# A hybrid attention and scan layer on eight cores: weight tiles split once, kept in DRAM, and loaded ready split

## What was changed

In block 0 the 20 xbc tiles are loaded raw and split as before, and then `w_hi` and `w_lo` are stored into a DRAM tensor, three loads behind the loading. In blocks 1 to 3 these 20 tiles are loaded from there, in two transfers of 512 KB into both halves of the slot; ScalarE and GpSimd skip them, and TensorE waits for the landing. A slot that was stored is refilled only when its stores have landed. The four xbc tiles that only block 3 has, and all other tiles, are split as before.

```diff
+KEPT = {key[2:]: n for n, key in enumerate(k for k in LOADS if k[0] == "x" and k[1] == 0)}
+def ready_split(l):
+    key = LOADS[l]
+    return key[0] == "x" and key[1] > 0 and key[2:] in KEPT
+SPLITS = [l for l in range(NL) if not ready_split(l)]
+SPLIT = {l: n for n, l in enumerate(SPLITS)}
+LANDED = [sum(2 if ready_split(i) else 1 for i in range(l % SLOTS, l + 1, SLOTS)) for l in range(NL)]
+STORE_LAG = 3
+def stores_of_slot(l):
+    return sum(2 for i in range(l % SLOTS, l + 1, SLOTS) if LOADS[i][0] == "x" and LOADS[i][1] == 0)
...
+        w_parts = nc.dram_tensor("w_parts", [len(KEPT), 2, P, KT * P], F32, kind="Internal").ap()
...
                     s, at = release(l - SLOTS)
                     sp.wait_ge(*s.at(at))
+                    if stores_of_slot(l - SLOTS):
+                        sp.wait_ge(*w_stored[l % SLOTS].at(stores_of_slot(l - SLOTS)))
+                if ready_split(l):
+                    first = LOAD[("x", 0) + LOADS[l][2:]]
+                    sp.wait_ge(*w_stored[first % SLOTS].at(stores_of_slot(first)))
+                    for part, to in enumerate((w_hi, w_lo)):
+                        sp.dma_start(to[:, l % SLOTS, :].bitcast(F32), w_parts[KEPT[LOADS[l][2:]], part]
+                                     ).then_inc(*w_landed[l % SLOTS].done())
+                    return
...
+            def store(l):
+                if l < 0 or LOADS[l][0] != "x" or LOADS[l][1] > 0:
+                    return
+                sp.wait_ge(*lo_ready.at(SPLIT[l] + 1))
+                for part, of in enumerate((w_hi, w_lo)):
+                    sp.dma_start(w_parts[KEPT[LOADS[l][2:]], part], of[:, l % SLOTS, :].bitcast(F32)
+                                 ).then_inc(*w_stored[l % SLOTS].done())
...
             for l in range(1, NL):
+                store(l - STORE_LAG)
                 load(l)
...
             def split_slot(l, n):
-                pe.wait_ge(*lo_ready.at(l + 1))
+                if ready_split(l):
+                    pe.wait_ge(*w_landed[l % SLOTS].at(LANDED[l]))
+                else:
+                    pe.wait_ge(*lo_ready.at(SPLIT[l] + 1))
...
             def split(l):
-                act.wait_ge(*w_landed[l % SLOTS].at(l // SLOTS + 1))
+                if ready_split(l):
+                    return
+                act.wait_ge(*w_landed[l % SLOTS].at(LANDED[l]))
...
             def split(l):
+                if ready_split(l):
+                    return
                 n = width(l)
-                pool.wait_ge(*hi_ready.at(l + 1))
+                pool.wait_ge(*hi_ready.at(SPLIT[l] + 1))
```

More of the change, by code:

```diff
@@ L393, in program @@
         w_landed = [Signal(f"w_landed{n}", 16) for n in range(SLOTS)]
+        w_stored = [Signal(f"w_stored{n}", 16) for n in range(SLOTS)]
         csb_landed = [Signal(f"csb_landed{n}", 16) for n in range(2)]
```

## The computation

```python
def hybrid_layer(x, c, ...):
    shift, scale, gate = jnp.split(jax.nn.silu(c) @ w_ada + b_ada, 3, axis=-1)
    h = standardize(x) * (1.0 + scale) + shift
    q, k, v, g_attn, z, xbc, dt_raw, g_merge = split_columns(h @ w_in, IN_WIDTHS)
    y_attn = sliding_window_sink_attention(rot(q), rot(k), v, sinks) * jax.nn.silu(g_attn)
    # xbc: depthwise causal convolution of width 4, SiLU, then the chunked scan over all 2048 rows
    y_ssd = mamba2_ssd_branch(z, xbc, dt_raw, conv_w, conv_b, dt_bias, a_log, d_skip, norm_w)
    g_a, g_s = jnp.split(jax.nn.sigmoid(g_merge + b_merge), 2, axis=-1)
    out = (g_a * (y_attn @ w_br_attn) + g_s * (y_ssd @ w_br_ssd)) @ w_out
    return standardize(ALPHA * x + gate * out) * ln_g + ln_b
```

## Where the time went without the edit

| | before |
|---|---|
| time, median of 2 runs | 1034.93 us (1031.35 to 1038.52) |
| profiled execution: time; span of the slowest core (core 5) | 1018.6 us; 1017.0 us |
| spans of the other cores | 1011.1 to 1015.8 us |
| TensorE busy | 893.8 us (88%) |
| VectorE busy | 797.6 us (78%) |
| ScalarE busy | 466.2 us (46%) |
| GpSimd busy | 587.6 us (58%) |
| HBM read / written by the core | 115.50 MB / 1.08 MB |
| mean granted TensorE clock, core 5 | 0.958 |

### Its profile

The page is one execution under the profiler, slowest core; times in us unless marked ns, Lnnn a source line. Parts: engine busy times, 40 slices in busy tenths (PEclk is TensorE's granted clock), DMA queues, the critical chain, the costliest instruction groups (busy, mean ns, idle before and its releaser), DMA issues. The chain is left out here.

```text
span 1017.0 us, 13530 instructions; the slowest of 8 cores (1011.1 to 1017.0 us)
## 1 busy us (share of the span) xinstructions
PE 893.8 (88%) x4936; PEld 760.9 (75%) x4936; DVE 797.6 (78%) x1200; ACT 466.2 (46%) x807; POOL 587.6 (58%) x307
## 2 busy tenths in 40 slices
PE   0479989989898989899989899899899988989975
PEld 0357777777687778687778698788688778988975
DVE  5869967898988899987896834977878856888854
ACT  3456644552544553544552345436345254554541
POOL 2646965633555644555644576674665685586552
PEclk9689989998999999999998999999999998999988
DMA  9692211341221252221323453443442453444451
GB/s 278 227 312 83 64 62 47 104 145 63 83 63 47 83 166 63 83 63 47 87 81 104 124 162 107 145 124 92 140 141 86 124 166 89 145 141 125 127 168 59
DMA packets 38610, 117.46 MB, mean 116 GB/s; under 512 B 3440, under 2 KB 12944, under 8 KB 37008
## 3 DMA queue, kind: packets, MB, share of 16 engines
q1 hardware_dynamic: 30176, 112.37, 36.1%
q10 hardware_dynamic: 8368, 4.23, 1.5%
HBM read 115.50 MB, written 1.08 MB: 115 GB/s over the span
## 5 line engine op out<-in xcount | busy, mean ns | idle before, releaser
L1829 POOL TENSOR_TENSOR w_lo<-w_raw,w_hi 128x1024 fp32r<-128x1024 f32 x166 | 407.7, 2463 | 298.3 <-ACT w_hi L883 298.0
L554 PE MATMUL ubank<-h_hi,w_hi 128*128 128x512 f32 (+3 forms) x944 | 348.8, 370 | 0.0
L556 PE MATMUL ubank<-h_hi,w_lo 128*128 128x512 f32 (+3 forms) x944 | 341.4, 362 | 0.0
L555 PE MATMUL ubank<-h_lo,w_hi 128*128 128x512 f32 (+3 forms) x944 | 340.9, 361 | 0.0
L556 PEld LDWEIGHTS ubank<-h_hi,w_lo 128*128 128x128 f32 x944 | 182.1, 193 | 26.8
L555 PEld LDWEIGHTS ubank<-h_lo,w_hi 128*128 128x128 f32 x944 | 183.0, 194 | 24.8 <-issue 0.5
L554 PEld LDWEIGHTS ubank<-h_hi,w_hi 128*128 128x128 f32 x944 | 182.6, 193 | 24.9 <-issue 0.5
L883 ACT ACTIVATE w_hi<-w_raw 128x1024 fp32r<-128x1024 f32 x166 | 173.7, 1052 | 43.0 <-PE ubank L556 35.4
L1390 DVE SCALAR_TENSOR_TENSOR conv<-ubank,prm,conv 128x509 f32<-128x509 f32 (+2 forms) x192 | 143.7, 749 | 21.5 <-ACT hist L1030 15.1
L1025 ACT ACTIVATE conv<-ubank,prm 128x512 f32<-128x512 f32 x64 | 49.4, 772 | 152.9 <-PE ubank L556 152.9
L1419 DVE SCALAR_TENSOR_TENSOR conv<-th,conv 128x512 f32<-128x512 f32 x64 | 101.4, 1585 | 0.0
(11 more groups left out here) (245 smaller groups left out, 1533.3 us busy)
## 6 DMA issues: line engine op xcount, KB each, us to landing
w_raw<-w_tiles SPq DMA_DIRECT2D x166, 512.0 KB, 3.7
ada_w<-w_ada SPq DMA_DIRECT2D x12, 1024.0 KB, 17.2
xn<-x SPq DMA_DIRECT2D x4, 2048.0 KB, 10.7
csb<-cs_dram ACTq DMA_DIRECT2D x8, 512.0 KB, 4.7
res<-x SPq DMA_DIRECT2D x1, 1024.0 KB, 8.1
out<-res SPq DMA_DIRECT2D x2, 512.0 KB, 2.7
w_raw<-w_tiles SPq DMA_DIRECT2D x4, 128.0 KB, 2.2
lng<-ln_g SPq DMA_DIRECT2D x1, 512.0 KB, 5.8
```

The source lines that it names most:

```text
L554: pe.matmul(out_ap, a_hi, m_hi, start=first, stop=False)
L555: pe.matmul(out_ap, a_hi, m_lo, start=False, stop=False)
L556: return pe.matmul(out_ap, a_lo, m_hi, start=False, stop=last)
L1829: pool.tensor_tensor(w_lo[:, l % SLOTS, 0:n], w_raw[:, l % SLOTS, 0:n], w_hi[:, l % SLOTS, 0:n].bitcast(F32), ALU.subtract).then_inc(*lo_r ...
```

## Expected

TensorE was taken to set the time in blocks 1 to 3, losing mostly waits at transposes that VectorE empties. Waits of 18 and 6 us saved, 1 us added, gave -23 us: 1012 us, from 994 to 1032 us.

## On the chip

Change in run time: -3.5%.

| | before | after |
|---|---|---|
| time, median of the runs | 1040.44 us (1018.39 to 1076.51, 10 runs) | 988.12 us (987.33 to 996.33, 11 runs) |
| ratio | | 0.9651, 95% interval 0.9591 to 0.9711 |
| profiled execution: time; span of the slowest core | 1018.6 us; 1017.0 us | 986.88 us; 985.1 us |
| TensorE, VectorE busy | 893.8, 797.6 us | 883.6, 727.3 us |
| ScalarE, GpSimd busy | 466.2, 587.6 us | 410.8, 438.7 us |

By the ratio the kernel is 3.5% faster. The ratio is not that of the two medians (0.950), since it compares undisturbed runs alone, and most of the ten runs before the change were disturbed. In three later sets of runs the kernel before took 1018.3, 1025.6 and 1017.35 us; against the first and the last, 988.12 us is a gain of 29 to 30 us, or 3%. I read the traces by the 31.9 us between the two profiled spans (core 5 before, core 0 after, each the slowest).

What follows compares the result with a forecast made beforehand.

Steps and rivals of the forecast that it cites:

- The gain comes through VectorE: Blocks 1 to 3: 148 us of GpSimd and 63 us of ScalarE go, neither bounds the kernel, so only VectorE's relief pays.
- The product is long because GpSimd subtracts meanwhile: SiLU product on VectorE: 1492 ns against 680 ns for an equally wide operation, read as waiting for SBUF during GpSimd's subtractions.
- Up to 29 us less VectorE work in blocks 1 and 2: 36 SiLU products fall towards 0.7 us, saving up to 0.8 us each, with less latency ahead of each transpose.
- 18 of 22.9 us of waits on the xw takes go: TensorE's waits at transposes into bank_x, until VectorE empties it into xw: 18 of 22.9 us estimated to go.
- 6 of the 12.9 us of waits go that end with xd: TensorE's waits at transposes ending with xd: 6 of 12.9 us go; block 3 keeps its z, branch and merge splits.
- The sum has only waits in it: Forecast sum: 24 us of TensorE's transpose waits off the path, plus 1 us for the first block, giving -23 us.
- The strongest way to a loss: Single queue: the first block's 20 pairs of stores exposed by 2 us each, 40 us, giving 1052 us; slower by over 2%: 0.07.
- 1 us allowed for it: First block: a slot is refilled only after its store, costing 1 us; the paired loads should otherwise stay hidden.
- The 40 us of exposed stores: First block: 20 pairs of stores exposed by 2 us each on the single queue, with the kernel then taking 1052 us.

## Afterwards

### Why the prediction was right in kind and too small

The main cause of the gain: the change takes 60 subtractions of 2.4 us from GpSimd, and a subtraction that reads SBUF keeps operations of VectorE standing until it ends. The largest part is the SiLU product (both inputs in SBUF), 1.93 us in the median instead of 0.68 us; the short scans and sums that prepare the decays, 6.5 instead of 2.9 us in the first of three such places, lie ahead of the longest waits. VectorE then empties the transposes' bank into `xw` late (the xw takes), and TensorE waits. With ScalarE's and GpSimd's work put back on top of the change the kernel took 1018.86 us, as before it (1018.3 us); with ScalarE's alone it took 988.39 us, as with the change (988.12 us); with GpSimd as long busy on fills that read nothing, 990.09 us (before, beside it: 1017.35 us). So the subtractions alone are worth 30.5 us, and all but 2 to 3 us of that hangs on their reading SBUF (29.9 us under the kernel before with none of GpSimd's work, 27.3 us with the fills).

Point by point:

- *The gain comes through VectorE, since neither GpSimd nor ScalarE bounds the kernel.* Right. VectorE's busy time fell from 797.6 to 727.3 us with the same 1200 instructions, and ScalarE's work put back alone cost nothing (988.39 us). Delaying VectorE by two additions per ready tile, with GpSimd and ScalarE left relieved, gave blocks 1 and 2 about their old length back (395.3 us for a stretch that took 394.3 us before the change and 360.7 us after it).
- *The product is long because GpSimd subtracts meanwhile.* Right, and sharper than I had it: it ends about 0.55 us after the subtraction, so it stands still rather than slows.
- *Up to 29 us less VectorE work in blocks 1 and 2, all of it from the products.* Too small. In the stretch just named the products did give back 29.2 us, but VectorE as a whole 55.9 us: the SiLU products of the B tiles, the sums and scans of the decays and the casts to `xw_hi` were held up as well. The prediction had no term for them, and three places with held-up scans and sums made 9.8 of the 22.9 us of waits. (Blocks 1 and 2 have 32 products; the 36 are those of the stretch from 200 to 550 us.)
- *18 of 22.9 us of waits on the xw takes go.* A little low: 20.3 us went, 2.6 us are left. That it came so near is partly luck, since the prediction had only the products going.
- *6 of the 12.9 us of waits go that end with xd, the other tile taken from that bank in block 3.* Wrong: 12.9 us are left. This is the step of the sum that failed outright. From the first z product to the last xbc product the kernel takes 205.5 us before and after, and no core of either kernel over 208.6 us. The twelve products that meet subtractions there are as long as ever (1627 and 1628 ns on the mean), and by the order of the program the splits that fall beside most of them are those of the z tiles, three loads ahead, which were kept.
- *The sum has only waits in it.* The missing term is the clock. After waits of up to 3.4 us TensorE's granted clock often stood at 1.2 GHz for some microseconds; between 200 and 560 us this cost 12.2 us before the change and 3.4 us after it, by the slices of the two slowest cores. The 8.8 us were not foreseen. The link to the waits was seen rather than isolated: the low slices came back when the waits did (clock 0.955 on the slowest core with all work put back, 0.943 with VectorE delayed, 0.979 after the change). The low clock did not cost time everywhere: from 20 to 60 us the core before had 0.77 and 0.59 and the core after 1.00, with TensorE idle more than half of the time, and the first 190 us were no longer for it.
- *The strongest way to a loss is the single queue for loads and stores; 1 us allowed for it.* Right that the traffic is hidden: with all but one pair of the stores and half the loads of the ready tiles taken away, the kernel took 987.68 us, 0.4 us less. The 40 us of exposed stores did not come, although the second load of a pair lands in 5.3 us and the input rows (xn) in 15.5 instead of 10.7 us.

The gain lies in one stretch, from the dt unit near the end of block 0 to the first z product of block 3: 394.3 us before and 360.7 us after on the two profiled cores, 33.6 us less (391.3 and 360.5 us on the mean of all eight cores, 30.8 us less). On the two cores it is made up of 20.2 us of waits on the xw takes (22.5 to 2.3), 1.5 us of waits for `xw_lo` (1.9 to 0.4) and about 9.6 us of clock (13.0 to 3.4, an estimate from windows of 2 us, by TensorE's busy time in them; 1.7 us of it lies past 580 us), 31.3 us in all; the rest is not attributed. Ahead of it the later core of the changed kernel was 2.2 us behind, which is a matter of cores: the eight have reached the dt unit at 188.3 us before and 188.7 us after on the mean. I had forecast 18 + 6 - 1 = 23 us. The time forecast, 1012 us, is a ratio of 0.978 to 1034.93 us, and 0.9651 was measured; 0.9651 x 1034.93 = 998.8 us lies in the range of 994 to 1032 us, while the median of the runs themselves, 988.12 us, lies below it, since the 1034.93 us came from runs that were longer than the kernel's usual 1018 us. That 998.8 us falls into the range owes something to this: from 1018.6 us the same 23 us would have given 995.6 us, and 988.12 us was measured. I should have forecast from the profiled 1018.6 us, which stood beside them.

### What to carry to other kernels

A GpSimd operation off the critical path is not free if it reads SBUF: look in the order of time for operations of VectorE that end half a microsecond after one of GpSimd, and compare minimum, median and maximum of one group. Look at the short ones too: sums of 32x1 took 148 ns in the median and up to 2020 ns, and they stood ahead of the longest waits. What counts is which of VectorE's operations the overlap falls on, and whether TensorE stands behind it, so moving the overlap can make it worse (here to 1.019 of the time before, from 1.001), while taking the reads away pays. A split that is needed again costs little to keep in DRAM where the queue has time: 21 MB more written and 31 MB more read were hidden.

### What the runs showed of the hardware that I had not expected

- GpSimd's fills (1290 columns, 1.19 us each on the mean) leave VectorE's product with two SBUF inputs at 0.68 us, its subtractions of the same total length don't. The scaling of `ybuf`, with one SBUF input tensor, stands beside both: two of them took 2.95 us beside fills, 3.03 us beside a subtraction and 0.88 us with neither.
- An operation of VectorE with one input in SBUF can stand too: the cast of 128x512 took 2.33 us instead of 0.41 us beside a subtraction. The taps, with one input in PSUM and one in SBUF, were between 734 and 752 ns in all 192 cases before the change, whatever GpSimd did.
- After a wait of 3.15 us and another of 1.88 us, ending 8 us apart, TensorE ran at 1.2 GHz for about 7 us, the matmuls being back to back by then; the low clock came after the waits had ended. Elsewhere it fell within the wait: the 2 us from 528 us, all of them idle, in the wait of 3.25 us, show 0.77.
